# Reordering VectorE's work inside the attention heads, and summing late columns one weight block earlier

## The chip, the cores and the metric

One core of one Trainium2 chip. The metric is the device time of the whole program in microseconds (us), the median of the timed runs. Engines: TensorE (PE; its weight loads are PEld), VectorE (DVE), ScalarE (ACT), GpSimd (POOL), SyncE (SP, which only issues transfers).

## What is computed

One decoder layer on 256 tokens of width 2048, in float32. Cut to what matters here:

```
mod = silu(c) @ w_ada + b_ada ; sh1, sc1, gt1, sh2, sc2, gt2 = split(mod, 6)
h = x * (1 + sc1) + sh1
xr, gr, q_c, kv_c, k_r, g_rnn, g_mla = split(h @ w_in)
y_rnn = rg_lru(xr, gr) @ w_rnn_out        # gates, decay, a scan over time, times gelu(gr)
y_mla = latent_attention(q_c, kv_c, k_r) @ w_mla_out      # 16 heads, causal softmax
mixed = (sigmoid(g_rnn) * y_rnn + sigmoid(g_mla) * y_mla) @ w_o
x = layer_norm(ALPHA * x + (1 + gt1) * mixed)
h = x * (1 + sc2) + sh2 ; x = layer_norm(ALPHA * x + (1 + gt2) * peer(h))
```

The adaLN matrix `w_ada` is 2048 x 12288. The first third of it is used before the heads; the rest is read in slices of 128 rows by 1024 columns (512 KB each), and VectorE adds every slice, times one entry of silu(c), into a sum of 128 x 1024. TensorE then adds that sum over its 128 partitions, with a column of ones.

## The kernel before

Each engine has an instruction list written out by hand, and the lists are tied by semaphores (`wait_ge` and `then_inc`). The order of the calls below is the order in which an engine runs.

**The heads.** The 16 attention heads run one after the other, with the projections of the recurrent branch woven in. Four heads make a group `g`; `n = h % 4` is the place in the group. In head `h`, TensorE does: the queries, keys and values of the head; the first half of a projection, `head_unit` 2h; the transposes of the head before; the scores of this head; at n = 0 and n = 1 a gate of the recurrence (`gate`); at n = 3 `mod_columns`; then `head_unit` 2h+1; and the attention product of the head before (`values`). A head unit is 48 matmuls on a 1 MB tile of `w_in` that has been split into a high part and a low part, so that three fast matmuls stand for one in float32. ScalarE writes the high part (`head_weight` in its list, L996 and L997). VectorE subtracts it from the tile, which gives the low part (`head_weight` in its list, L1495), and raises `wlo_ok`. TensorE's unit i waits for `wlo_ok >= i + 1` (L707).

In VectorE's list for head `h`, `late_weight(h)` is the low part of unit 2h+1, which TensorE uses in this same head, and `next_weight(h)` that of unit 2h+2, for the next head. `maxima` (L1390 to L1395) masks the scores and takes their row maxima, for which it waits for TensorE; `normalize` (L1399 to L1402) scales the probabilities after ScalarE's exponentials. `gelu_argument`, `decay` and `scan` belong to the recurrence, of which ScalarE's `recurrence` does the sigmoids and exponentials at n = 1. `modulate(g, a, b)` adds the `w_ada` slices a to b - 1 of this group's 16 (L1470, the first one L1472). Each needs its slice landed. There are three buffers (`ada_raw`), and GpSimd issues the load of slice i when slice i - 3 has been used:

```
if i >= 3:
    pool.wait_ge(mod_used, i - 2)
pool.dma_start(ada_raw[i % 3], ...)
```

**The blocks after the heads.** Six weight blocks of four units each (numbers 12 to 17, `B_G2` on) follow. For each unit ScalarE writes the high part (L1081, two buffers, so it waits until the unit two before has been used), VectorE the low part (`weight`, L1501), and then TensorE runs it. After most weights VectorE calls `chunk_rows(g, i)`: two more slices of `w_ada` (L1599 and L1597), 16 slices for each pair of blocks. The sum of the first pair is complete at `mod_used >= 5 * KT`, that of the second at `6 * KT` (`KT` is 16). TensorE's `late_columns(4)` waits for each of these and adds the two sums over the partitions; VectorE's `columns(4, 2)` then adds the result to `modc`.

Ring loads of `w_in` are issued by SP as units are used; the head's own weights by SP as well (L365, L366), and those of the gates once for each group (L370).

Of the kernel before, what the change touches and what calls it, by code (L numbers as in the profile page):

```python
# [21 lines left out]
HEADS = 16  # L22
# [78 lines left out]
def build(nc, t, out):  # L101
    with ExitStack() as ctx:
        def sem(name):
            return ctx.enter_context(nc.semaphore(name))
# [19 lines left out]
        def infront(off, n):  # L124
            return front[:, off:off + n]
# [120 lines left out]
        def by_tile(part):  # L246
            return part.rearrange("p (k s) -> p k s", k=KT)
# [47 lines left out]
        h_s, h_neg, h_exp, h_p, h_t, h_tout, h_o, h_oout = (sem(f"h_{n}") for n in ("s", "neg", "exp", "p", "t", "tout", "o", "oout"))  # L295
# [9 lines left out]
        whi_ok, wlo_ok, shi_ok, slo_ok = (sem(n) for n in ("whi_ok", "wlo_ok", "shi_ok", "slo_ok"))  # L305
# [243 lines left out]
        def _(pe):  # L549
            def mm(o, l, r, start, stop, **k):  # L550
                return pe.matmul(o, l, r, start=start, stop=stop, skip_group_check=True, **k)  # L551
# [165 lines left out]
            for h in range(HEADS):  # L717
                g, n = h // 4, h % 4
                b, s = B_XR + 2 + h // 2, 2 * (h % 2)
# [22 lines left out]
            transposes(HEADS - 1)  # L742
            values(HEADS - 1)

            def split_blocks(b0, src, evac, ready, token=False, first=0, rounds=2, between=None):

                hi, lo = by_tile(src[0]), by_tile(src[1])
                with pe.Fori(first, rounds) as g:
                    for k2 in range(2):
                        if k2 and between is not None:  # L750
                            between()
                        evac(g, k2)
                        o = ps[:, 2 * k2:2 * k2 + 2, :]
                        oc = o.rearrange("p b (h c) -> p (b h) c", h=2)
                        for s in range(RING):
                            pe.wait_ge(wlo_ok, g * 8 + (4 * (b0 + k2 - B_SPLIT) + s + 1))
                            ready(s)
                            wh = whi[s % 2].rearrange("p (t c) -> p t c", t=4)
                            wl = wlo[s].rearrange("p (t c) -> p t c", t=4)
                            for k in range(4):  # L760
                                kt = 4 * s + k
                                start, end = kt == 0, kt == KT - 1
                                if token:
                                    for T in range(NT):
                                        rows = slice(T * P, (T + 1) * P)
                                        mm(o[:, T, :], hi[:, kt, rows], wh[:, k, :], start, False)
                                        mm(o[:, T, :], hi[:, kt, rows], wl[:, k, :], False, False)
                                        last = mm(o[:, T, :], lo[:, kt, rows], wh[:, k, :], False, end)
                                else:
                                    for m in range(4):  # L770
                                        cols = slice(m * P, (m + 1) * P)
                                        mm(oc[:, m, :], wh[:, k, cols], hi[:, kt, :], start and m % 2 == 0, False)
                                        mm(oc[:, m, :], wh[:, k, cols], lo[:, kt, :], False, False)
                                        last = mm(oc[:, m, :], wl[:, k, cols], hi[:, kt, :], False, end)
                            last.then_inc(unit_used, 1)
# [11 lines left out]
            def late_columns(n):  # L787
                for i in range(2):
                    pe.wait_ge(mod_used, (n + i + 1) * KT)
                    mod_columns(infront(o_acc2 + 1024 * (n + i - 4), 1024), i)  # L790

            def branch_blocks(first, rounds, between=None):

                split_blocks(B_G2, S_HT, lambda g, k: pe.wait_ge(out_act, g * 2 + (B_G2 + k - 1)),
                             first=first, rounds=rounds, between=between, ready=lambda s: pe.wait_ge(slo_ok, s + 1))

            def attended_blocks(first, rounds):

# [5 lines left out]
                split_blocks(B_O, S_MIX, lambda g, k: pe.wait_ge(out_dve, g * 2 + (9 + k)), token=True,  # L804
                             first=first, rounds=rounds, ready=lambda s: pe.wait_ge(slo_ok, 12 + s + 1))

            def late_sums(n):
                pe.wait_ge(h_oout, HEADS)
                late_columns(n)

            branch_blocks(0, 2)
            branch_blocks(2, 3, between=lambda: late_sums(4))
            pe.wait_ge(out_act, B_RNN)
            modulation(0)
            split_blocks(B_RNN, S_HG, lambda g, k: pe.wait_ge(out_dve, g * 2 + (1 + k)), ready=lambda s: pe.wait_ge(slo_ok, 8))
# [445 lines left out]
        def _(dve):  # L1261
# [77 lines left out]
            for j in range(4):  # L1339
                part = at(R_G + KT * S + 1024 * j, 1024)  # L1340
                for kt in range(KT):
                    i, s = kt // 8, kt // 2 % RING
# [54 lines left out]
            def normalize(h):  # L1397
                dve.wait_ge(h_exp, h + 1)
                me.do(V.reciprocal(srec, ssum))  # L1399
                me.wait()  # L1400
                me.do(TS(sc[:, 0:P], sc[:, 0:P], srec[:, 0:1], None, ALU.mult))
                TS(sc[:, P:3 * P], sc[:, P:3 * P], srec[:, 1:2], None, ALU.mult).then_inc(h_p, 1)  # L1402
# [38 lines left out]
            def decay(g):  # L1441
                qq = at(R_HG + 1024 * g, 1024)
                dve.wait_ge(in_gate_ok, g + 1)
                me.do(TT(ii, ii, xc, ALU.mult))
                me.wait()
                dve.wait_ge(sqrt_ok, g + 1)
                me.do(TT(ii, ii, tp, ALU.mult))
                me.wait()
                dve.wait_ge(decay_ok, g + 1)
                me.do(STT(ii, qq, 1.0, ii, ALU.add, ALU.mult))  # L1450
# [13 lines left out]
            def modulate(g, first, last):  # L1464
                for kt in range(first, last):
                    i = KT * g + kt
                    dve.wait_ge(in_ada[i % 3], 16 * (i // 3 + 1))
                    if kt:
                        dve.wait_ge(mod_used, i)
                        STT(ada_acc, ada_raw[i % 3], cact[:, kt:kt + 1], ada_acc, ALU.mult, ALU.add).then_inc(mod_used, 1)  # L1470
                    else:
                        TS(ada_acc, ada_raw[i % 3], cact[:, 0:1], None, ALU.mult).then_inc(mod_used, 1)  # L1472
# [35 lines left out]
            def next_weight(h):  # L1508

                if h + 1 < HEADS:  # L1510
                    head_weight(2 * h + 2)
# [8 lines left out]
            def late_weight(h):  # L1520

                if h:
                    head_weight(2 * h + 1)

            for h in range(HEADS):
                g, n = h // 4, h % 4
                if n == 0:
                    gelu_argument(g)
                    late_weight(h)
                    modulate(g, 0, 3)  # L1530
                    maxima(h)
                    next_weight(h)
                    normalize(h)
                    modulate(g, 3, 5)
                if n == 1:
                    late_weight(h)
                    modulate(g, 5, 8)
                    maxima(h)
                    next_weight(h)
                    normalize(h)  # L1540
                    modulate(g, 8, 11)
                if n == 2:
                    late_weight(h)
                    decay(g)
                    modulate(g, 11, 13)
                    maxima(h)
                    next_weight(h)
                    normalize(h)
                    modulate(g, 13, 16)
                if n == 3:  # L1550
                    scan(g)
                    late_weight(h)
                    maxima(h)
                    next_weight(h)
                    columns(g, 1)
                    if g < 3:
                        convolve(g + 1)
                    normalize(h)
# [4 lines left out]
            def two_blocks(g, b0, evac, more, extra, between=None):  # L1563

                for k in range(2):
                    weight(g, b0 + k, 2)
                    if extra is not None:
                        extra(g, 4 * k)
                    weight(g, b0 + k, 3)
                    if extra is not None:  # L1570
                        extra(g, 4 * k + 1)
                    if k == 1 and between is not None:
                        between()
                    weight(g, b0 + k + 1, 0)
                    evac(g, b0 + k)
                    if extra is not None:
                        extra(g, 4 * k + 2)
                    weight(g, b0 + k + 1, 1)
                    if extra is not None:
                        extra(g, 4 * k + 3)  # L1580
                    if more is not None:
                        more(g, b0 + k)
# [223 lines left out]
            for e in range(TOPK):  # L1806
                s, q = first_u[e], e // GROUP
# [91 lines left out]
```

## Time and profile before

| | |
|---|---|
| median of 3 runs | 2367.12 us (2367.07 to 2368.12) |
| the profiled execution, its own time | 2367.12 us |
| its span in the profile | 2365.4 us |
| PE / PEld busy | 88% / 60% |
| DVE / ACT / POOL busy | 63% / 24% / 32% |
| mean granted TensorE clock | 0.928 |

The heads take from about 208 to 554 us of the span, the six blocks after them up to about 706. The first output projections, the second layer's start and the long expert stage follow. A busy share is an average over these stages, so the argument is made from the rows of one stage. Clock 1.00 is 2.4 GHz and 0.50 is 1.2 GHz.

### The profile page before, as it was taken

What the parts mean: (1) busy time and instruction counts of PE and PEld (TensorE: products, weight loads), DVE (VectorE), ACT (ScalarE), POOL (GpSimd) and SP (SyncE); (2) the same over time, 40 slices, a digit from 0 to 9 for tenths busy, and PEclk for the clock granted to TensorE, in tenths of its full rate; (3) what the DMA queues carried; (4) which work ended last, traced back from release to release, by engine and by line L of the source; (5) the groups of instructions that cost most, each with busy time, mean ns of one, the idle gap of its engine ahead of it and who ended that gap; (6) DMA issues with size and microseconds to landing.
All of it is one profiled execution on the core that took longest, in us unless ns stands there. A gap on an engine that the chain in (4) does not pass through costs nothing.

```text
span 2365.4 us, 26246 instructions
## 1 busy us (share of the span) xinstructions
PE 2074.9 (88%) x9124; PEld 1419.3 (60%) x9124; DVE 1486.8 (63%) x2122; ACT 576.7 (24%) x1102; POOL 767.4 (32%) x766
## 2 busy tenths in 40 slices
PE   4899999999999999899887878878888778878887
PEld 4788999989999998788443333333333333333333
DVE  5736867767876566488566556656666666566344
ACT  1012554453333333311111111101112122111101
POOL 0000010011110000016655554554554555544661
PEclk7899999999999999899988999898898888898998
DMA  9976676767987675678999999999999999999996
GB/s 357 385 221 215 234 245 223 245 231 248 366 315 257 203 256 168 232 263 348 415 421 421 422 422 422 421 422 422 422 422 421 422 422 422 422 422 421 422 421 256
DMA packets 216162, 809.92 MB, mean 342 GB/s; under 512 B 24824, under 2 KB 45968, under 8 KB 149520
## 3 DMA queue, kind: packets, MB, share of 16 engines
q0 software_dynamic: 92160, 604.02, 62.6%
q1 hardware_dynamic: 123264, 204.11, 25.4%
q8 instruction: 55, 0.90, 0.2%
q10 hardware_dynamic: 656, 0.66, 0.1%
q14 instruction: 27, 0.22, 0.0%
HBM read 806.64 MB, written 2.10 MB: 342 GB/s over the span
## 4 chain that ended last, share of the span: by engine, by line
PE 52%; DMA 20%; DVE 9%; issue 7%; POOL 7%; ACT 4%; SPq 1%; POOLq 0%; ACTq 0%; DVEq 0%
PE ps L551 52%; DMA front<-in_peer_u,arena 11%; DMA arena<-in_peer_u,arena 4%; DVE arena L1348 2%; POOL front L502 2%; DMA front<-in_peer_v,arena 2%; DMA arena<-in_peer_v,arena 2%; DVE front L1824 1%; DMA front<-in_w_ada 1%; POOL arena L502 1%; POOL arena L494 1%; DVE arena L1824 1%; POOL front L494 1%; POOL arena L482 1%; SPq L335 1%
## 5 line engine op out<-in xcount | busy, mean ns | idle before, releaser
L551 PE MATMUL ps<-arena 128*128 128x512 f32 (+4 forms) x2190 | 647.9, 449 | 128.9 <-ACT arena L1174 78.5
L551 PE MATMUL ps<-front,arena 128*128 128x512 f32 (+1 forms) x1344 | 637.6, 633 | 122.6 <-ACT arena L1174 111.4
L551 PEld LDWEIGHTS ps<-arena 128*128 128x128 f32 (+1 forms) x2190 | 381.1, 201 | 383.9 <-issue 258.1
L551 PEld LDWEIGHTS ps<-front,arena 128*128 128x128 f32 x1344 | 275.1, 207 | 479.1 <-issue 367.0
L1824 DVE CUSTOM_DVE_ANT_0 arena<-arena 128x2048 f32<-128x2048 f32 x120 | 274.1, 2292 | 271.0 <-DMA arena<-in_peer_u,arena 270.3
L1824 DVE CUSTOM_DVE_ANT_0 front<-front,arena 128x2048 f32<-128x2048 f32 x120 | 274.0, 2292 | 194.8 <-DMA front<-in_peer_u,arena 193.4
L551 PE MATMUL ps<-split_f,split_ring 128*128 128x256 f32 x896 | 255.0, 285 | 0.0
L1162 ACT ACTIVATE arena<-arena 128x4 f32<-128x4 f32 x64 | 13.3, 207 | 959.6 <-DVE arena L1804 943.0
L1501 DVE TENSOR_TENSOR split_ring<-front,split_pada 128x2048 fp32r<-128x2048 f32 x72 | 164.9, 2292 | 123.5 <-ACT split_pada L1081 122.9
L482 POOL COPY arena<-arena 128x4 uint32 (+1 forms) x122 | 86.0, 705 | 341.3 <-PE ps L551 341.0
L1081 ACT ACTIVATE split_pada<-front 128x2048 fp32r<-128x2048 f32 x70 | 134.0, 1914 | 253.2 <-PE ps L551 253.2
L453 POOL DMA_DIRECT2D arena<-in_w_ada x64 | 34.2, 535 | 492.3 <-DVEq L1413 198.5
L551 PE MATMUL ps<-arena,front 128*128 128x256 f32 (+1 forms) x864 | 189.7, 379 | 3.8 <-DVE arena L1361 3.5
L502 POOL DMA_INDIRECT front<-in_peer_v,arena x155 | 167.3, 1079 | 66.1 <-issue 41.0
L551 PE MATMUL ps<-split_ht,split_pada 128*128 128x256 f32 x640 | 182.1, 285 | 0.0
L551 PEld LDWEIGHTS ps<-arena,front 128*128 128x128 f32 x864 | 164.3, 197 | 26.6 <-DVE arena L1361 3.6
L551 PEld LDWEIGHTS ps<-split_f,split_ring 128*128 128x128 f32 x896 | 173.4, 193 | 0.0
L494 POOL DMA_INDIRECT arena<-in_peer_u,arena x120 | 150.6, 1255 | 53.5 <-issue 32.5
L494 POOL DMA_INDIRECT front<-in_peer_u,arena x120 | 148.8, 1240 | 52.1 <-issue 29.4
L551 PEld LDWEIGHTS ps<-split_ht,split_pada 128*128 128x128 f32 x640 | 123.7, 193 | 0.0
L502 POOL DMA_INDIRECT arena<-in_peer_v,arena x93 | 105.4, 1134 | 44.0 <-POOL arena L482 25.1
L551 PE MATMUL ps<-split_f,split_pada 128*128 128x256 f32 x384 | 109.8, 286 | 0.6 <-DVE split_ring L1501 0.6
(259 smaller groups left out, 2798.2 us busy)
## 6 DMA issues: line engine op xcount, KB each, us to landing
front<-in_w_in SPq DMA_DIRECT2D x68, 1024.0 KB, 7.5
arena<-in_w_ada POOLq DMA_DIRECT2D x128, 512.0 KB, 6.1
front<-in_w_ada SPq DMA_DIRECT2D x64, 512.0 KB, 7.8
front<-in_w_rnn_out SPq DMA_DIRECT2D x16, 1024.0 KB, 5.8
front<-in_w_mla_out SPq DMA_DIRECT2D x16, 1024.0 KB, 5.2
front<-in_w_o SPq DMA_DIRECT2D x16, 1024.0 KB, 5.1
front<-in_peer_wq SPq DMA_DIRECT2D x13, 1024.0 KB, 6.6
arena<-in_w_ukv SPq DMA_DIRECT2D x16, 512.0 KB, 5.6
```

The lines of the kernel that those rows point to most:

```text
L335: sp.dma_start(ring[s].rearrange("p (t h c) -> p t h c", t=2, h=2)[:, :, h, :], ada_g[:, bass.ds(i * 8 + 2 * s, 2), h, j, :]).then_inc(in_ ...
L453: pool.dma_start(ada_raw[i % 3], ada_v[:, i % KT:i % KT + 1, 2 * D + 1024 * (i // KT):2 * D + 1024 * (i // KT + 1)].rearrange("p t c -> p ...
L482: me.do(pool.tensor_copy(ix[:, e % 8:e % 8 + GROUP], arena[:, bass.ds(H * TOPK + (o_idx + e), GROUP)].bitcast(U32)))
L494: pool.indirect_dma_start(uslot[s], None, t["peer_u"][0], bass.IndirectOffsetOnAxis(idxu[:, s:s + 1], 0)).then_inc(in_u[s], 16)
L502: pool.indirect_dma_start(vslot[s], None, t["peer_v"][0], bass.IndirectOffsetOnAxis(idxv[:, s:s + 1], 0)).then_inc(in_v[s], 16)
L551: return pe.matmul(o, l, r, start=start, stop=stop, skip_group_check=True, **k)
L1081: A(whi[s % 2], ring[s], ACT.Copy).then_inc(whi_ok, 1)
L1162: me.do(A(zs[:, c0:c1], zu[:, c0:c1], ACT.Sigmoid, scale=GELU_S))
L1348: STT(part, raw, cact[:, kt:kt + 1], part, ALU.mult, ALU.add).then_inc(ada_used, 1)
L1501: TT(wlo[s], ring[s], whi[s % 2].bitcast(F32), ALU.subtract).then_inc(wlo_ok, 1)
L1824: V.tensor_tensor_reduce(uslot[s], uslot[s], h2[T], 1.0, 0.0, ALU.mult, ALU.add, zraw[:, s:s + 1]).then_inc(dots_done, 1)
```

## The change

In VectorE's list the 16 `modulate` steps of a group are spread otherwise over its heads, and change places with other calls. `decay` goes ahead of `late_weight`. In TensorE's list `late_columns(4)` leaves the middle of the last pair of blocks (it stood between blocks 16 and 17) and goes ahead of that pair (between 15 and 16). VectorE's `columns(4, 2)` moves from the second to the first block of that pair. Nothing is computed otherwise.

```diff
-            branch_blocks(2, 3, between=lambda: late_sums(4))
+            pe.wait_ge(h_oout, HEADS)
+            late_columns(4)
+            branch_blocks(2, 3)
...
                 if n == 0:
                     gelu_argument(g)
                     late_weight(h)
-                    modulate(g, 0, 3)
                     maxima(h)
                     next_weight(h)
+                    modulate(g, 0, 3)
                     normalize(h)
-                    modulate(g, 3, 5)
+                    modulate(g, 3, 6)
                 if n == 1:
+                    modulate(g, 6, 8)
                     late_weight(h)
-                    modulate(g, 5, 8)
                     maxima(h)
                     next_weight(h)
+                    modulate(g, 8, 10)
                     normalize(h)
-                    modulate(g, 8, 11)
+                    modulate(g, 10, 13)
                 if n == 2:
+                    decay(g)
                     late_weight(h)
-                    decay(g)
-                    modulate(g, 11, 13)
                     maxima(h)
                     next_weight(h)
+                    modulate(g, 13, 16)
                     normalize(h)
-                    modulate(g, 13, 16)
...
-                    if k == 1 and between is not None:
+                    if k == 0 and between is not None:
                         between()
                     weight(g, b0 + k + 1, 0)
```

`late_sums(n)` was the wait for `h_oout` and `late_columns(n)`; the `between` argument of `split_blocks` and `branch_blocks`, which called it ahead of the second block, is gone.

## Rows read from the trace of the kernel before

**Rows 1.** Two stages: PE, PEld, DVE, ACT, POOL busy; clock; DMA share; GB/s.
```profile
208.00:554.00 346.00, 341.54 (x2453) 317.48 (x2452) 256.93 (x346) 173.24 (x296) 32.33 (x61) 1.00 0.68 229
554.00:706.00 152.00, 148.56 (x1213) 147.96 (x1211) 116.86 (x75) 58.59 (x33) 26.51 (x50) 0.98 0.95 341
```

**Rows 2.** Waits of PE in the heads, 208 to 554: total, times, longest.
```profile
PE ps L551 <- ACT arena L1011: 3.4, 5, 0.8
```

**Rows 3.** PE timeline: first matmuls of units 11 and 13 (group 1), 29 (group 3).
```profile
330.16 0.39 PE L551 MATMUL ps<-split_f,split_between 128*128 128x256 f32 x1
...
350.90 0.39 PE L551 MATMUL ps<-split_f,split_between 128*128 128x256 f32 x1
...
523.21 0.39 PE L551 MATMUL ps<-split_f,split_between 128*128 128x256 f32 x1
```

**Rows 4.** DVE timeline, group 1 from the end of `next_weight(5)`; last row: group 3.
```profile
340.98 0.16 DVE L1399 RECIPROCAL arena<-arena 128x2 f32<-128x2 f32 x1
...
341.64 4.06 DVE L1470 SCALAR_TENSOR_TENSOR arena<-arena 128x1024 f32<-128x1024 f32 x3
345.61 1.22 DVE L1495 TENSOR_TENSOR split_ring<-front,split_between 128x1024 fp32r<-128x1024 f32 x1
347.88 1.22 DVE L1444 TENSOR_TENSOR front<-front 128x1024 f32<-128x1024 f32 x1
...
362.34 1.22 DVE L1455 TENSOR_TENSOR arena<-arena,front 128x1024 f32<-128x1024 f32 x1
...
366.06 1.23 DVE L1460 TENSOR_TENSOR arena<-front,arena 128x1024 f32<-128x1024 f32 x1
...
511.95 0.16 DVE L1399 RECIPROCAL arena<-arena 128x2 f32<-128x2 f32 x1
```

**Rows 5.** POOL timeline: a slice load issued after the slice before.
```profile
344.60 0.53 POOL L453 DMA_DIRECT2D arena<-in_w_ada  x1 [0.86 <-DVE arena L1470]
```

**Rows 6.** Transfers issued at 257.60, 344.60, 515.58, 312.85: size, us to landing.
```profile
arena<-in_w_ada POOLq DMA_DIRECT2D x1, 512.0 KB, 8.2
...
arena<-in_w_ada POOLq DMA_DIRECT2D x1, 512.0 KB, 7.1
...
arena<-in_w_ada POOLq DMA_DIRECT2D x1, 512.0 KB, 4.7
...
arena<-in_w_ada POOLq DMA_DIRECT2D x1, 512.0 KB, 3.9
```

**Rows 7.** DVE timeline, group 1: `maxima(4)`, `next_weight(4)` and its end, `late_weight(5)`.
```profile
307.04 0.55 DVE L1390 TENSOR_TENSOR arena<-ps,arena 128x384 f32<-128x384 f32 x1
...
310.62 0.16 DVE L1399 RECIPROCAL arena<-arena 128x2 f32<-128x2 f32 x1
...
322.87 1.23 DVE L1495 TENSOR_TENSOR split_ring<-front,split_between 128x1024 fp32r<-128x1024 f32 x1 [8.92 <-ACT split_hg L997]
```

**Rows 8.** Timelines of ACT, DVE, PE at the ends of blocks 15 and 16.
```profile
646.74 1.03 ACT L1103 ACTIVATE arena<-ps 128x1024 f32 x1 [3.94 <-PE ps L551]
...
649.59 2.29 DVE L1501 TENSOR_TENSOR split_ring<-front,split_pada 128x2048 fp32r<-128x2048 f32 x1 [1.96 <-ACT split_pada L1081]
651.80 2.60 DVE L1597 SCALAR_TENSOR_TENSOR front<-arena,front 128x1024 f32 x2
...
669.48 4.94 PE L551 MATMUL ps<-arena,front 128*128 128x1 f32 x32
```

**Rows 9.** PE after two idle stretches, and the granted clock of three windows.
```profile
1177.51 1.19 PE L551 MATMUL ps<-front,arena 128*128 128x512 f32 x1 [5.56 <-ACT arena L1174]
...
1776.83 1.22 PE L551 MATMUL ps<-front,arena 128*128 128x512 f32 x1 [5.95 <-ACT arena L1174]
...
674.30:679.00 4.70, 4.70 (x25) 4.70 (x26) 3.11 (x3) 0.00 (x0) 1.06 (x2) 0.57 0.67 241
...
1177.50:1184.10 6.60, 6.59 (x9) 2.77 (x10) 0.00 (x0) 0.74 (x3) 4.78 (x6) 0.54 1.01 421
...
1776.80:1781.40 4.60, 4.57 (x6) 2.04 (x7) 0.00 (x0) 0.85 (x3) 3.03 (x4) 0.56 1.02 424
```

More of the change, by code:

```diff
@@ L743, in _, with split_blocks @@
             values(HEADS - 1)
-            def split_blocks(b0, src, evac, ready, token=False, first=0, rounds=2, between=None):
+            def split_blocks(b0, src, evac, ready, token=False, first=0, rounds=2):
                 hi, lo = by_tile(src[0]), by_tile(src[1])
@@ L749, in split_blocks @@
                     for k2 in range(2):
-                        if k2 and between is not None:
-                            between()
                         evac(g, k2)
@@ L790, in late_columns, with branch_blocks @@
                     mod_columns(infront(o_acc2 + 1024 * (n + i - 4), 1024), i)
-            def branch_blocks(first, rounds, between=None):
+            def branch_blocks(first, rounds):
                 split_blocks(B_G2, S_HT, lambda g, k: pe.wait_ge(out_act, g * 2 + (B_G2 + k - 1)),
-                             first=first, rounds=rounds, between=between, ready=lambda s: pe.wait_ge(slo_ok, s + 1))
+                             first=first, rounds=rounds, ready=lambda s: pe.wait_ge(slo_ok, s + 1))
             def attended_blocks(first, rounds):
@@ L805, in output_blocks @@
                              first=first, rounds=rounds, ready=lambda s: pe.wait_ge(slo_ok, 12 + s + 1))
-            def late_sums(n):
-                pe.wait_ge(h_oout, HEADS)
-                late_columns(n)
             branch_blocks(0, 2)
-            branch_blocks(2, 3, between=lambda: late_sums(4))
+            pe.wait_ge(h_oout, HEADS)
+            late_columns(4)
+            branch_blocks(2, 3)
             pe.wait_ge(out_act, B_RNN)
```

## The prediction, on record before the change was run

> **What bounds the kernel now.** I read the page first, then the busy time by stage, the waits of TensorE in the stage that the change touches, and the timelines of each engine there. The stage view [rows 1] shows the heads at 341.54 us of PE in 346 and the six blocks after them at 148.56 in 152, both at a clock near 1.00. VectorE has room: 256.93 of 346 and 116.86 of 152. So in both stages TensorE's list sets the end, and VectorE matters only where a low part or a slice sum comes later than TensorE wants it. The waits say the same: in all the heads PE waited 3.4 us, five times, at most 0.8 us, for ScalarE's copy of the transposed probabilities [rows 2]; no wait on VectorE stands there. That is the most the heads can give back. The question is how much slack each of VectorE's results has, and which one the new order uses up.
>
> **Third head of a group (n = 2): the step that decides.** Here `late_weight` is wanted by the second unit, which in group 1 starts at 350.90 [rows 3]. Before, VectorE was done with it by 347.88, when `decay` began [rows 4], 3.0 us early. Count the new list from the same point, the end of `next_weight(5)` at 340.98 [rows 4]. That point doesn't move: it waits for ScalarE, which was inside `recurrence`, and ScalarE's list is not edited. Prices by start to start of the same calls [rows 4]: `normalize` 341.64 - 340.98 = 0.66; three slices 345.61 - 341.64 = 3.97, so 1.32 each; `late_weight` 347.88 - 345.61 = 2.27; `decay` is three instructions like that of 347.88, 3 x 1.22 = 3.66.
>
> Before, three slices stood between this point and `late_weight(6)` with `normalize`. Now five slices (8 to 12), `normalize` and `decay` do. Were no slice late: 340.98 + 2.64 + 0.66 + 3.97 + 3.66 + 2.27 = 354.18, which is 3.3 us after 350.90. That is the lower end of the stall, and it needs no assumption about transfers.
>
> The slices will be late, though. Three buffers hold slices 8, 9 and 10; slice 12 is loaded into the buffer of slice 9. Slice 9 is used at 340.98 + 2.64 = 343.62; GpSimd issues 0.3 us after such a use (two slices from 341.64 end at 344.28, the load goes out at 344.60 [rows 4, 5]), so at 343.94. The load that was issued at 344.60, among the same head weights and gate weights, took 7.1 us [rows 6]. Slice 12 lands at 351.04, is added by 352.36, `decay` ends at 356.02, `late_weight` at 358.29. Stall: 7.4 us. With the shortest landing of these rows, 3.9, it would be 4.2; with the longest, 8.2, it would be 8.5. I take the row of the same place, 7.1.
>
> The other groups: from the end of `next_weight` to the unit it is the same 9.9 us in groups 0, 1 and 2 (three times, one shown), and 523.21 - 511.95 = 11.3 in group 3 [rows 3, 4]. Group 0 has the landing of 8.2, so 8.5. Group 2 is as group 1, 7.4. Group 3 has 1.3 us more slack and a landing of 4.7, as no head weights are loaded at its end: 7.4 - 1.3 - 2.4 = 3.7. Sum 8.5 + 7.4 + 7.4 + 3.7 = 27.0 us; without late slices 3 x 3.3 + 2.0 = 11.9; with 8.2 everywhere 3 x 8.5 + 7.2 = 32.7.
>
> What is late next? Behind `late_weight(6)` VectorE has `maxima(6)`, `next_weight(6)`, slices 13 to 15, `normalize`, `scan` and `late_weight(7)`. TensorE is now 7.4 us later too. VectorE goes on from 358.3: 310.62 - 307.04 = 3.6 for `maxima` and `next_weight` [rows 7], 3 x 1.32, 0.66, `scan` 366.06 + 1.23 - 362.34 = 5.0 [rows 4] and 2.3 come to 373.8. Before, `late_weight(7)` was done by 367.3 + 2.3 = 369.6, so it is 4.2 us later, and TensorE 7.4. It has caught up, so stalls don't add up within a group, and each group starts with the old distances.
>
> **First and second head.** At n = 0 `maxima` started right when the scores were done, both orders wait for that, and `next_weight` follows at once as before [rows 7]. No gain. Then eight slices in a row (0 to 7) stand ahead of `late_weight(5)`, which waited for ScalarE until 322.87 [rows 7] and is wanted at 330.16 [rows 3]. Each slice from 3 on needs its own load after the use of the one three back. With 1.32 a slice from 310.62, 0.3 to issue and 3.9 to land (the row of 312.85 [rows 6]), slice 3 lands at 316.2, slice 6 at 321.7, slice 7 at 323.0, and `late_weight(5)` is done at 326.6; with 7.1 each, slice 6 lands at 328.1 and it is done at 333.0. Between 3.6 us of spare and 2.8 us late; I take 0, as the place's own row is the short one. The extra `modulate` work after `normalize` at n = 1 lies in slack that is already counted above.
>
> **Clock.** Idle PE lowers its clock here: after 5.56 us of idle the next 6.6 us ran at a mean 0.54, after 5.95 us the next 4.6 us at 0.56 [rows 9]. That is 6.6 x 0.46 = 3.0 and 4.6 x 0.44 = 2.0 us lost. A stall of 7.4 us in the heads is of that size, where the stage now runs at 1.00 [rows 1]. I take 2.3 a stall, 4 x 2.3 = 9.2; the ends are 0 and 4 x 3.0 = 12.
>
> **Late columns.** Before, TensorE spent 4.94 us on them at 669.48 without a wait [rows 8], and the 4.7 us behind them had a clock of 0.57 [rows 9]. In the new place TensorE arrives when block 15 ends, 646.7 (ScalarE's gate starts there [rows 8]). The first sum is ready: half of 4.94, 2.5 us. The second needs the last two slices of the pair, which stand behind `weight` of unit 1 of block 16. ScalarE's part of that weight is released only by the end of block 15, so TensorE waits for work that its own last unit started: weight from 649.59, slices from 651.80, done at 654.40 [rows 8]. Then 2.5 us more: 656.9. That is 10.2 us in place of 4.94, +5.2. The clock fall moves along; partly it may lie in the wait, so the difference lies between -2.0 (the 4.7 x 0.43 of before gone) and +1.0 (3.0 in its place); I take 0. `columns` takes 0.2 us in slack.
>
> **Sum.** 27.0 + 9.2 + 5.2 = +41.4 us on the span of 2365.4, 2406.8. The execution's own time is 1.7 us above its span and equals the median, 2367.12; so 2408.5 us, given as 2409.
>
> **Rivals.**
> - *Landings are quick*: with fewer loads in flight the slices come in 3.9 us or less and only VectorE's order is paid, 11.9 to 3 x 4.2 + 2.9 = 15.5, with the clock 0 to 9.2, and 5.2: +17 to +30, 2384 to 2397. For it: DMA share is only 0.68 [rows 1]. Against: the loads that SP issues at exactly this place stay. The Trainium skill (DMA: Bandwidth & Descriptors, Measured in the section Bandwidth) has 1 MB alone at 6.15 us; an estimate from it for 512 KB is about 3.1 us, by which no slice wait would be left and the sum would be this rival's low end. The measured 7.1 is in company, and I go by it.
> - *The second head stalls too*: loads of 7.1 us in the chain of eight slices, 3 us at `late_weight(5)` in four groups, 12 and 0 to 4 of clock: +53 to +57, 2420 to 2425.
> - *No slower*: VectorE's slack swallows the new order, and the low-clock stretch hides in the columns' wait. In the heads that needs the third head's chain 3.3 us shorter than its own durations; it decides only there. Then TensorE would gain at most 3.4 us from [rows 2] and 2.0 of clock, against the 5.2 of the columns: 2367. A time below 2362 would need the columns' wait gone also, and that wait is tied to TensorE's own last unit.
> - *The moves do nothing in the heads*: as at n = 0; then +5, 2372.
>
> **How the numbers follow.** First case (2398 to 2419 by itself) 0.62, quick landings 0.18, second-head stall 0.13, only the columns 0.03, no slower 0.04. The range 2388 to 2425 leaves out half of the quick landings, the last two and a little above. A measurement of this kernel tells 0.2%, 5 us, from no change: faster 0.02, same 0.04, slower 0.94.
>
> **What would show it.** In the new profile: four PE idle stretches of 4 to 9 us, each released by L1495, ahead of the second unit of the third head, beginning at about 264, 362, 457 and 554; VectorE idle before a L1470 released by the transfer of `w_ada`; `decay` directly ahead of L1495; clock of 0.5 behind each stall; a PE wait of about 5 us on L1597 between two lots of 16 column matmuls. Wrong would be: no DMA wait at L1470 (quick landings), a stall at the second head (L1495 after two slices), or a PE without those gaps.

## The result, and the profile after

The changed kernel takes 2408.73 us (median of 4 runs, 2407.72 to 2410.21) against 2367.62 for the kernel before (4 runs). The ratio is 1.0164, with a 95% interval of 1.0151 to 1.0176: slower by about 1.6%. The profiled execution has a span of 2408.9 us and took 2410.6 itself.

First the stages. The rows below are cut at the same four matmuls in both kernels, each the first one behind a wait that both have: in block 12, behind block 17, in the output blocks of `w_o`, and in the second layer's queries. Columns: window, its length, busy time (count) of PE, PEld, DVE, ACT, POOL, granted clock, DMA share, GB/s. The kernel before:

```profile
208.00:565.70 357.70, 352.61 (x2543) 328.35 (x2542) 264.61 (x350) 179.25 (x298) 34.45 (x65) 1.00 0.68 231
565.70:706.32 140.62, 137.49 (x1120) 137.13 (x1121) 109.50 (x72) 52.91 (x31) 24.39 (x46) 0.98 0.95 344
706.32:912.11 205.79, 203.19 (x1652) 200.72 (x1652) 129.11 (x78) 70.51 (x39) 7.42 (x14) 1.00 0.68 227
912.11:1125.25 213.14, 205.47 (x965) 177.11 (x965) 145.62 (x236) 49.18 (x70) 47.34 (x32) 0.97 0.73 266
1125.25:2365.40 1240.15, 1010.07 (x2112) 432.09 (x2112) 717.25 (x1221) 200.83 (x636) 651.77 (x603) 0.89 0.99 414
```

The changed kernel:

```profile
208.00:603.98 395.98, 363.52 (x2544) 339.20 (x2542) 265.25 (x351) 179.29 (x298) 34.45 (x65) 0.94 0.62 209
603.98:750.83 146.85, 137.55 (x1120) 137.10 (x1121) 109.47 (x72) 52.92 (x31) 24.39 (x46) 0.97 0.91 329
750.83:956.62 205.79, 203.19 (x1652) 200.72 (x1652) 129.11 (x78) 70.51 (x39) 7.42 (x14) 1.00 0.68 227
956.62:1167.93 211.31, 203.35 (x964) 175.58 (x964) 145.43 (x236) 49.17 (x70) 47.54 (x32) 0.98 0.73 268
1167.93:2408.90 1240.97, 1009.60 (x2112) 431.72 (x2112) 717.34 (x1221) 200.84 (x636) 659.77 (x603) 0.89 0.99 413
```

The heads are 38.3 us longer, the six blocks 6.2. The third stage is the same to the hundredth; the last two are 1.8 shorter and 0.8 longer. Sum: 43.5, the difference of the two spans. So all of it arises where the two edits are, and no later stage takes anything back.

In the heads, VectorE's busy time is the same (264.6 and 265.3). What is new is PE's idle time, called a stall below. These are all of PE's waits on VectorE in the heads of the changed kernel (start, duration, and in brackets the idle time ahead and its releaser); before, no wait on VectorE stood in the heads, and the units of [rows 3] began without any [rows 2]:

```profile
272.57 0.55 PE L551 MATMUL ps<-split_f,split_between 128*128 128x256 f32 x1 [8.47 <-DVE split_ring L1491]
...
368.66 0.55 PE L551 MATMUL ps<-split_f,split_between 128*128 128x256 f32 x1 [7.53 <-DVE split_ring L1491]
...
437.30 0.36 PE L551 MATMUL ps<-split_f,split_between 128*128 128x256 f32 x1 [1.05 <-DVE split_ring L1491]
...
464.18 0.55 PE L551 MATMUL ps<-split_f,split_between 128*128 128x256 f32 x1 [7.01 <-DVE split_ring L1491]
...
557.86 0.55 PE L551 MATMUL ps<-split_f,split_between 128*128 128x256 f32 x1 [4.00 <-DVE split_ring L1491]
```

L1491 is the low part of a weight (L1495 before). The four long waits stand ahead of the second unit of each third head. This is VectorE ahead of the second of them, in group 1; before, it is the stretch of [rows 4]:

```profile
351.13 2.67 DVE L1466 SCALAR_TENSOR_TENSOR arena<-arena 128x1024 f32<-128x1024 f32 x2
353.71 0.16 DVE L1395 RECIPROCAL arena<-arena 128x2 f32<-128x2 f32 x1
...
354.38 1.28 DVE L1466 SCALAR_TENSOR_TENSOR arena<-arena 128x1024 f32<-128x1024 f32 x1
357.55 1.29 DVE L1466 SCALAR_TENSOR_TENSOR arena<-arena 128x1024 f32<-128x1024 f32 x1 [1.90 <-DMA arena<-in_w_ada]
361.30 1.28 DVE L1466 SCALAR_TENSOR_TENSOR arena<-arena 128x1024 f32<-128x1024 f32 x1 [2.46 <-DMA arena<-in_w_ada]
362.51 1.22 DVE L1440 TENSOR_TENSOR front<-front 128x1024 f32<-128x1024 f32 x1
...
366.16 1.22 DVE L1491 TENSOR_TENSOR split_ring<-front,split_between 128x1024 fp32r<-128x1024 f32 x1
```

Slices 8 to 10 (L1466) run without a wait. Slices 11 and 12 each wait for their transfer, then come the three steps of `decay` from L1440 on, and only then the weight that TensorE wants. The load of slice 12 went out at 354.10 and took 7.2 us from issue to landing.

The clock falls inside each stall (its mean there is 0.60 to 0.76) and stays at half for 3 to 5 us behind it. Two such windows, and one a little behind the columns of a fourth head, where the kernel before had 1.00 in this group:

```profile
368.66:371.62 2.96, 2.96 (x14) 2.96 (x15) 2.89 (x6) 0.99 (x4) 0.00 (x0) 0.50 0.04 10
557.86:562.78 4.92, 4.92 (x23) 4.92 (x24) 4.75 (x8) 0.99 (x4) 0.00 (x0) 0.50 0.03 9
...
392.10:395.52 3.42, 3.42 (x18) 3.42 (x17) 3.38 (x9) 0.21 (x2) 0.00 (x0) 0.50 0.00 1
```

At half clock the matmuls of a unit start 0.21 us apart, at full clock 0.12 us:

```profile
393.02 0.41 PE L551 MATMUL ps<-split_f,split_ring 128*128 128x256 f32 x1
393.23 0.41 PE L551 MATMUL ps<-split_f,split_between 128*128 128x256 f32 x1
...
395.68 0.28 PE L551 MATMUL ps<-split_f,split_between 128*128 128x256 f32 x1
395.80 0.28 PE L551 MATMUL ps<-split_ht,split_between 128*128 128x256 f32 x1
```

So 1 us at half clock costs about 0.44 us here.

And the late columns in their new place, to be held against [rows 8]: first PE, then ScalarE, then VectorE.

```profile
684.72 1.84 PE L551 MATMUL ps<-arena,front 128*128 128x1 f32 x16
692.74 3.57 PE L551 MATMUL ps<-arena,front 128*128 128x1 f32 x16 [6.17 <-DVE front L1593]
```

```profile
685.02 1.02 ACT L1099 ACTIVATE arena<-ps 128x1024 f32 x1 [3.94 <-PE ps L551]
685.94 1.90 ACT L1077 ACTIVATE split_pada<-front 128x2048 fp32r<-128x2048 f32 x1
```

```profile
687.88 2.29 DVE L1497 TENSOR_TENSOR split_ring<-front,split_pada 128x2048 fp32r<-128x2048 f32 x1 [1.95 <-ACT split_pada L1077]
690.09 2.60 DVE L1593 SCALAR_TENSOR_TENSOR front<-arena,front 128x1024 f32 x2
```

TensorE does the first lot, and then waits 6.17 us for the two slices (L1593) which VectorE adds behind a weight whose high part (L1077) ScalarE could only begin behind the gate (L1099), which waits for the end of block 15.

### The profile page after: what moved, and what is told of

It reads as the page before. It is cut to its first block, busy times and chain, and to the rows that moved or that the text cites. A ratio compares the mean times of both kernels' runs of the same rounds, so it can differ in the third digit from the quotient of the medians.

```text
span 2408.9 us, 26246 instructions
## 1 busy us (share of the span) xinstructions
PE 2084.0 (87%) x9124; PEld 1428.6 (59%) x9124; DVE 1487.2 (62%) x2122; ACT 576.8 (24%) x1102; POOL 775.6 (32%) x766
## 4 chain that ended last, share of the span: by engine, by line
PE 47%; DMA 18%; DVE 15%; issue 8%; POOL 6%; ACT 4%; SPq 1%; DVEq 0%; POOLq 0%; ACTq 0%
PE ps L551 47%; DMA front<-in_peer_u,arena 13%; DVE front L1820 3%; DVE arena L1820 2%; DMA arena<-in_peer_u,arena 2%; POOL front L502 2%; DVE arena L1344 1%; POOL arena L502 1%; POOL arena L494 1%; DMA arena<-in_w_ada 1%; POOL front L494 1%; DMA front<-in_w_ada 1%; SPq L335 1%; POOL arena L482 1%; DMA arena<-in_peer_v,arena 1%
## 5 line engine op out<-in xcount | busy, mean ns | idle before, releaser
L453 POOL DMA_DIRECT2D arena<-in_w_ada x64 | 34.2, 535 | 517.8 <-DVEq L1409 198.6
L1077 ACT ACTIVATE split_pada<-front 128x2048 fp32r<-128x2048 f32 x70 | 134.0, 1914 | 257.8 <-PE ps L551 257.8
L551 PEld LDWEIGHTS ps<-split_f,split_ring 128*128 128x128 f32 x896 | 178.4, 199 | 0.0
L458 POOL DMA_DIRECT2D arena<-in_w_ada x64 | 33.9, 530 | 241.2 <-DVE front L1593 102.2
```

What stands on the lines that cost most here:

```text
L453: pool.dma_start(ada_raw[i % 3], ada_v[:, i % KT:i % KT + 1, 2 * D + 1024 * (i // KT):2 * D + 1024 * (i // KT + 1)].rearrange("p t c -> p ...
L458: pool.dma_start(ada_raw2[kt % 4], ada_v[:, kt:kt + 1, bass.ds(n * 1024 + 4 * D, 1024)].rearrange("p t c -> p (t c)")).then_inc(in_ada2[kt ...
L1077: A(whi[s % 2], ring[s], ACT.Copy).then_inc(whi_ok, 1)
```

## Experiments

All ratios are against runs of the kernel before on the same chip as the experiment. On those chips the kernel before had medians of 2363.7 to 2367.7 us.

**One edit alone: `heads_only`.** The kernel before with only VectorE's part of the change in the heads (the first three `if n ==` blocks of the diff).

> The kernel before with VectorE's new order in the heads only; the late columns stay where they were. My account (stalls ahead of the second unit of each third head, about 27 us, and low clock behind them, about 10 us): +36 to +39 us on the kernel before, about 2405, with the same idle stretches of 8.5, 7.5, 7.0 and 4.0 us as in the changed kernel. Rival (the two edits feed each other, the shifted slice loads or clock of one making the other dearer): less than +33, as the parts would then not add up.

Measured: 2402.11 us, ratio 1.0160 (1.0144 to 1.0177), so +34 to +42 us. The PE waits are close to those of the changed kernel (the fifth, at group 2's second head, is 0.39 us):

```profile
272.02 0.55 PE L551 MATMUL ps<-split_f,split_between 128*128 128x256 f32 x1 [8.53 <-DVE split_ring L1495]
...
367.24 0.55 PE L551 MATMUL ps<-split_f,split_between 128*128 128x256 f32 x1 [7.10 <-DVE split_ring L1495]
...
462.60 0.55 PE L551 MATMUL ps<-split_f,split_between 128*128 128x256 f32 x1 [7.09 <-DVE split_ring L1495]
...
556.06 0.55 PE L551 MATMUL ps<-split_f,split_between 128*128 128x256 f32 x1 [3.77 <-DVE split_ring L1495]
```

The stage up to block 12 ends at 602.30, 36.6 us later than before. The rival, that each edit makes the other dearer, falls: the ratios of the two single edits add up to 1.97%, that of the change is 1.64%, so the two cost no more together than apart.

**The other edit alone: `cols_only`.** TensorE's part of the change and the `k == 0` line, VectorE's heads as before.

> The kernel before with only the late columns moved to between blocks 15 and 16. My account (PE waits for the two slices behind the weight that its own last unit released): one idle stretch of about 5 to 6 us ahead of the second lot of column matmuls, +5 to +6.5 us, about 2373. Rival (the wait hides the low clock that followed the columns before, so that it costs nothing): +3 or less. Rival (the clock falls for longer): +7 or more.

Measured: 2373.86 us, ratio 1.0037 (1.0021 to 1.0053), +5 to +12.5 us. The whole-kernel interval can't tell the first account from the third, but the profile can: the blocks take 147.27 us (568.87 to 716.14) against 140.62, +6.65, with the same 6.17 us wait. That is a little above the account's 6.5 and below the third's 7; and the half clock behind the wait lasts 6.8 us (657.62 to 664.40), as long as that behind the columns before, so the clock doesn't fall for longer. The span of this execution is 11.0 us longer than that of before; 3.2 of the rest is in the heads, where nothing is edited, and where one more stretch of half clock stood, of 6.8 us.

```profile
657.62 2.72 PE L551 MATMUL ps<-arena,front 128*128 128x1 f32 x12 [6.17 <-DVE front L1593]
...
568.87:716.14 147.27, 137.97 (x1120) 137.52 (x1121) 109.45 (x72) 52.90 (x31) 24.39 (x46) 0.97 0.90 328
```

**Which call makes the stall: `weight_before_decay`.** As `heads_only`, and:

```diff
                 if n == 2:
-                    decay(g)
                     late_weight(h)
+                    decay(g)
                     maxima(h)
```

> As heads_only, but in the third head late_weight goes ahead of decay again (slices 10 to 12 stay ahead of it). My account: decay is 3.66 us of each stall and the rest is the five slices and their landings, so stalls of about 4.8, 3.8, 3.4 and 0.3 us, with 1.0 at group 2's second head 13 us in all, and clock of 2 to 8 us: +15 to +21, 2383 to 2389. Rival (decay alone is the cause, the slices have slack): +0 to +3. Rival (the slices alone are the cause, decay would have been hidden): +33 or more.

Measured: 2385.42 us, ratio 1.0086 (1.0067 to 1.0105). The waits are 4.65, 3.90 and 4.21 us; group 3 has none left, and the second heads of groups 0 and 2 wait 0.53 and 1.29 us. In `heads_only` they were 8.53, 7.10, 7.09 and 3.77, so putting `decay` back takes off 3.9, 3.2, 2.9 and 3.8, near its 3.66. Both one-sided rivals fall: in groups 0 to 2 `decay` is about half of the stall, the slices the other half. In group 3 `decay` alone makes the difference between a stall and none.

```profile
269.03 0.55 PE L551 MATMUL ps<-split_f,split_between 128*128 128x256 f32 x1 [4.65 <-DVE split_ring L1495]
...
361.48 0.55 PE L551 MATMUL ps<-split_f,split_between 128*128 128x256 f32 x1 [3.90 <-DVE split_ring L1495]
...
454.52 0.55 PE L551 MATMUL ps<-split_f,split_between 128*128 128x256 f32 x1 [4.21 <-DVE split_ring L1495]
```

**The weight back in its place: `weight_first`.** As `heads_only`, and:

```diff
                 if n == 1:
...
                     normalize(h)
-                    modulate(g, 10, 13)
                 if n == 2:
-                    decay(g)
                     late_weight(h)
+                    modulate(g, 10, 13)
+                    decay(g)
                     maxima(h)
```

> As heads_only, but slices 10 to 12 move behind late_weight of the third head, and late_weight ahead of decay: that weight has its old place again, directly behind normalize of the second head, two slices earlier than before. All other moves of the change in the heads stay. My account: no stall at the third head; what is left is about 1 us in group 2's second head (eight slices in a row ahead of late_weight): 0 to +3 us, 2367 to 2371. Rival (the moved slices at the first and second head, or the load pattern, cost by themselves): +5 or more.

Measured: 2365.81 us, ratio 1.0003 (0.9992 to 1.0013): no difference. All the long waits are gone (three of 0.4 to 0.8 us are left), though the change's other moves remain, the eight slices in a row ahead of the second head's weight among them. The whole cost in the heads hangs on what stands between the second head's `normalize` and the third head's weight.

**Are the late transfers part of it: `five_buffers`.** As `heads_only`, with VectorE's order untouched, but five slice buffers for groups 0 and 1.

```diff
+        ada_slot = [i % 5 if i < 2 * KT else i % 3 for i in range(4 * KT)]
...
-                if i >= 3:
-                    pool.wait_ge(mod_used, i - 2)
+                earlier = [j for j in range(i) if ada_slot[j] == ada_slot[i]]
+                if earlier:
+                    pool.wait_ge(mod_used, earlier[-1] + 1)
```

> As heads_only, but groups 0 and 1 have five slice buffers (two more in arena space that is free until the later heads' outputs), groups 2 and 3 three as before: the loads of slices 11 and 12 go out long ahead, VectorE's order is untouched. My account: in groups 0 and 1 no wait for a transfer stands ahead of late_weight and the stalls fall to VectorE's own work, 3.3 us each; in groups 2 and 3 they stay near 7.0 and 4.0. So 8.5 + 7.5 - 6.6 = 9.4 us of idle less than heads_only, and 1 to 4 us of clock: 2391 to 2396. Rival (the slices' lateness costs nothing, the order alone is the stall): the same time as heads_only, about 2405. Rival (more loads in flight delay the ring loads): later than heads_only.

Measured: 2391.61 us, ratio 1.0111 (1.0092 to 1.0130). Groups 0 and 1, with the buffers, and 2 and 3, without:

```profile
266.58 0.55 PE L553 MATMUL ps<-split_f,split_between 128*128 128x256 f32 x1 [3.37 <-DVE split_ring L1497]
...
359.00 0.35 PE L553 MATMUL ps<-split_f,split_between 128*128 128x256 f32 x1 [3.37 <-DVE split_ring L1497]
...
453.06 0.55 PE L553 MATMUL ps<-split_f,split_between 128*128 128x256 f32 x1 [7.05 <-DVE split_ring L1497]
...
546.41 0.55 PE L553 MATMUL ps<-split_f,split_between 128*128 128x256 f32 x1 [3.89 <-DVE split_ring L1497]
```

In one kernel the same order costs 3.37 us where the slices are there, and 7.05 where they are not. The 3.37 is VectorE's own work (3.3 in the prediction's sum), the rest is the wait for the slices. The rival of an order that alone makes the stall would have had the time of `heads_only`, ratio 1.0160; its interval and this one's don't meet. In group 1 VectorE now runs slices 10 to 12 as one block:

```profile
348.88 4.06 DVE L1472 SCALAR_TENSOR_TENSOR arena<-arena 128x1024 f32<-128x1024 f32 x3
352.85 1.22 DVE L1446 TENSOR_TENSOR front<-front 128x1024 f32<-128x1024 f32 x1
```

**The clock behind the columns: `split_columns`.** The kernel before, with the two late sums' column matmuls apart (`late_sums` now does the second alone).

```diff
             branch_blocks(0, 2)
+            pe.wait_ge(h_oout, HEADS)
+            late_columns(4, (0,))
             branch_blocks(2, 3, between=lambda: late_sums(4))
```

> The kernel before with the first late sum's eight columns between blocks 15 and 16, where that sum is ready, and the second's where both stood, between 16 and 17. The same matmuls. My account of the clock: the 4.9 us stretch of one-column matmuls is followed by 6.8 us at half clock, of which about 2 us are lost; two stretches of 2.5 us may not be, so -2 to 0 us, 2365.5 to 2367.6, with no half clock near 672. Rival (the clock fall has nothing to do with the columns' stretch): no change and the half clock stays. Rival (two lots each draw a fall): +1 to +2.

Measured: 2365.47 us, ratio 1.0001 (0.9991 to 1.0011). The blocks are 3.1 us shorter (137.51 against 140.62) at a clock of 1.00, and no half clock stands there. The total doesn't show it, so the forecast of 0 to 2 us is neither confirmed nor refuted by the time: in this execution the heads ended 2.0 us later, at 567.74, with the clock down behind the columns of three fourth heads, where the kernel before had it in one. That pointed to the heads' own column matmuls.

```profile
567.74:705.25 137.51, 134.38 (x1120) 134.01 (x1121) 109.55 (x72) 52.91 (x31) 24.29 (x46) 1.00 0.98 351
```

One caution: `heads_only` and `five_buffers` have both lots together, as before, and no half clock behind them; the blocks of `heads_only` took 137.51 too. Of the five profiles with the two lots together, in the old place, two have 6.8 us of half clock behind them (the kernel before and `weight_before_decay`), one 3.4 us (`weight_first`) and two none. So a long stretch of columns can be followed by the fall, and isn't always. That splitting them prevents it isn't shown by this profile alone.

**All late columns apart: `split_late`, and those of the heads too: `split_all`.** `split_late` also puts one lot of `late_columns(6)` between the first two output blocks. `split_all` adds:

```diff
+                if n == 3:
+                    pe.wait_ge(mod_used, KT * (g + 1))
+                    pe.wait_ge(h_qkout, h + 1)
+                    mod_columns(ada_acc, 0, range(4))
                 if h:
                     transposes(h - 1)
                 scores_of(h)
...
-                    pe.wait_ge(mod_used, KT * (g + 1))
-                    mod_columns(ada_acc, 0)
+                    mod_columns(ada_acc, 0, range(4, 8))
```

> split_columns, and the second pair of late sums (columns for the slices 6 and 7 of 1024) split as well: one lot between the first two output blocks, one where both stood. Account of the clock (a stretch of one-column matmuls of 4.9 us draws a fall, one of 2.5 us seldom does): the span from the first matmul of block 12 that waited for its low part to the first one of the output stage's next step is 3 us shorter at the first pair and 1 to 3 us at the second, so 2360 to 2364 where the kernel before has about 2365. Rival (the fall comes with any such stretch): no change.

> split_late, and in the heads the eight column matmuls at n = 3 in two lots of four, one ahead of the transposes and one behind the scores. Account of the clock: the falls of 3.4 us that followed these columns in one to three of the four groups come less often, 0 to -4 us on split_late, 2357 to 2364. Rival (those falls come from all the small float32 work between two head units, not from the columns): as split_late. Rival (the added waits cost): slower than split_late by 1 us or more.

Measured: `split_late` 2364.73 us, ratio 0.9991 (0.9981 to 1.0001), not told from no change, which leaves its forecast (1 to 5 us less) and its rival (no change) both open. No half clock is left behind the late columns of either pair, but its heads ended at 571.20, with half clock behind the columns of all four fourth heads. `split_all` 2361.26 us, ratio 0.9972 (0.9962 to 0.9983), faster than the kernel before by 0.3%, than `split_late` by 3.5 us, and than the changed kernel by about 46 us (1.0164 against 0.9972). In its profile no low clock is left in the heads and blocks, and both are the shortest of all these kernels:

```profile
208.00:563.10 355.10, 349.97 (x2540) 325.81 (x2538) 263.62 (x350) 178.37 (x297) 34.45 (x65) 1.00 0.69 233
563.10:700.59 137.49, 134.36 (x1120) 133.99 (x1121) 109.54 (x72) 52.91 (x31) 24.39 (x46) 1.00 0.97 351
```

The same small float32 matmuls still stand between the two head units, so the rival that puts the falls down to all of them together is not borne out, and the added waits cost nothing that the total shows. Its 11 runs lie within 4.5 us (2358.82 to 2363.3), the 11 of `split_late` within 7.2, and the 21 of the kernel before within 12 (2361.01 to 2372.95).

## Why the prediction came out as it did

**The bound and the place: right.** TensorE's list sets the end in both stages, and the only new waits of more than 1.1 us are at the two places named.

**The stall at the third head: right in mechanism and size.** Forecast 8.5, 7.4, 7.4 and 3.7 us; measured 8.47, 7.53, 7.01 and 4.00. The split of it holds: 3.3 us for VectorE's order alone, measured 3.37 twice in `five_buffers`; `decay` 3.66 of it, confirmed at 2.9 to 3.9 in `weight_before_decay`. Taking the landing from the row in the same place (7.1, of [rows 6]) and not the shortest one was the choice that mattered; the new load took 7.2. The rival of quick landings falls with that. Its estimate of 3.1 us for 512 KB, from the 1 MB figure of the Trainium skill (DMA: Bandwidth & Descriptors, Measured in the section Bandwidth), is for a transfer alone, and the page's figure is the time in which the DMA engines are busy with it, not that from issue to landing. The load here had company: SP issued 1.25 MB of head and gate weights within 1 us of it (353.18 to 354.69), and the DMA share from its issue to its landing was 1.00. What a load alone takes in this place no run shows.

**Nothing else is late afterwards: right.** No wait stands at unit 15 or at the start of a group, and the third stage is the same to the hundredth.

**The second head: taken as 0, was 1.05 us** in group 2 only. The sum had it between 3.6 us early and 2.8 us late. The rival of 3 us in each group was the right mechanism at a tenth of its price.

**The clock: near in sum, but partly by luck.** Forecast 9.2 us, 2.3 for each stall. Behind the four stalls the clock was at half for 3.48, 2.96, 3.02 and 4.92 us, 14.4 in all, which at 0.44 us lost for each is 6.3. The forecast took the loss from mean clocks of rows with other matmuls, which was too much for these. Another 4.5 us (10.2 us at half clock) come from three falls of 3.4 us each, behind the column matmuls of the fourth heads in groups 1 to 3, which I had not foreseen; the profile before had such a fall in group 0 only. Together 10.8. That fits what is left of the stage: 38.3 - 28.1 = 10.2 once the five waits are off, and 11.0 with the 0.8 us by which TensorE's old waits on ScalarE became shorter. That the falls of the fourth heads belong to the change is not shown: unchanged heads had one to four of them.

**The late columns: mechanism right, term a little small.** Forecast +5.2, measured +6.2 (+6.65 alone). Half of the 4.94 us row was taken as the price of the first lot. That row lay partly in low clock already (from about 671.6 on), and at full clock the lot takes 1.84. Also TensorE was done with block 15 0.3 us before ScalarE's gate started (684.72 and 685.02), from which the forecast counted. So the wait behind the first lot was 6.17 and not 5.2, and the second lot, at low clock, took 3.57 and not 2.5. That the clock would neither gain nor lose by the move was right: 6.8 us at half before (671.55 to 678.38), 7.0 behind the wait now.

**The total: 2409 forecast, 2408.73 measured.** The near agreement owes something to chance. The clock behind the stalls was put 2.9 us too high, and the falls at the fourth heads, 4.5 us, were not in the sum at all. That leaves the clock 1.6 us short; with 1.05 at the second head and 1.0 at the columns 3.7 us were missing, of which 0.8 were made up by shorter old waits and 1.0 by the last two stages, which no step spoke of. The spans differ by 43.5 where I had 41.4, and the profiled execution was 1.8 us slower than the median.

## What to carry to other kernels

Before work is moved ahead of a result on one engine, take from the profile how early that result comes (3.0 us here) and add up what would now stand ahead of it; VectorE was 74% busy in this stage and the weight was late all the same. Work that draws on a ring of buffers has two prices: its own time when the ring is full, and issue plus landing for each item beyond the ring. When a sum is fetched at the end of a block, ask whether its last addend stands behind something which that same block's end releases.

## What the hardware showed that I had not expected

Short lots of one-column float32 matmuls were followed by half clock though TensorE did not idle. In the four profiles of kernels whose heads are those of before, eight such columns in a fourth head were followed by 3.4 us at half clock, twice by 6.8, in one, two, three and four of the four groups (stage ends at 565.7 to 571.2 us). With the same columns in two lots, apart, `split_all` had none in the heads. It is not only these columns: in the same profile 3.4 us of half clock begin at 700.6, behind 32 float32 matmuls of 128x128 and 1.9 us of idle, where the kernel before has none. Much of the spread of this kernel's times (12 us over 21 runs, against 4.5 over the 11 of `split_all`) may come from there; the profiles fit that, but one profile of each kernel doesn't prove it.
